# Row remainders on two engines, and the overflow table's products in wider operations

**Profiler page.** How to read it: one execution, slowest core, us unless ns; L and a number is a source line. 1 busy time by engine, 2 the same in 40 slices (tenths; PEclk the granted TensorE clock), 3 DMA queues, 4 the chain that set the end, 5 groups by cost and what they waited for, 6 DMA issues and landing times.

```text
span 1412.1 us, 22279 instructions
## 1 busy us (share of the span) xinstructions
PE 1369.5 (97%) x8309; PEld 1162.6 (82%) x8309; DVE 1073.7 (76%) x1227; ACT 855.1 (61%) x969; POOL 89.5 (6%) x126
## 2 busy tenths in 40 slices
PE   7999999999999998999999999999999999999995
PEld 7887788899998986778888888888888888888884
DVE  4477766755555743698888898899889888888987
ACT  4654544444443446367777777767777777777772
POOL 1353021000000003000000000000000000000000
PEclk9999999999999999999999999999999999999998
DMA  9530015766643420679899999999999999999991
GB/s 304 161 125 31 2 32 157 230 214 190 187 157 120 150 90 1 225 271 366 295 366 366 321 366 368 319 367 346 339 368 320 366 366 322 366 366 322 367 368 64
DMA packets 293713, 355.20 MB, mean 252 GB/s; under 512 B 7117, under 2 KB 266251, under 8 KB 293643
## 3 DMA queue, kind: packets, MB, share of 16 engines
q1 hardware_dynamic: 293642, 354.25, 75.1%
HBM read 353.17 MB, written 1.05 MB: 251 GB/s over the span
## 4 chain that ended last, share of the span: by engine, by line
PE 55%; DVE 1%; issue 0%; ACT 0%; DVEq 0%
PE banks L758 54%; PE banks L1462 1%; DVE bn L2304 0%; DVE x_tok L2322 0%; DVE x_tok L2557 0%; DVE x_tok L2327 0%; PE banks L1420 0%; DVE out_lo L2480 0%; ACT out_hi L1900 0%; DVE exp_ht_lo L1986 0%; DVE exp_h L2514 0%; ACT exp_ht_hi L1517 0%; DVE mean_var L2311 0%; DVE variance_eps L2313 0%; DVEq L2549 0%
## 5 line engine op out<-in xcount | busy, mean ns | idle before, releaser
L2410 DVE TENSOR_TENSOR exp_w_lo<-raw,exp_w_hi 128x2048 fp32r<-128x2048 f32 x264 | 599.8, 2290 | 64.7 <-ACT exp_w_hi L1517 62.2
L1517 ACT ACTIVATE exp_w_hi<-raw 128x2048 fp32r<-128x2048 f32 x264 | 499.2, 1913 | 18.4 <-PE banks L758 18.4
L758 PE MATMUL banks<-exp_w_hi,gathered_hi 128*128 128x512 f32 x704 | 283.0, 402 | 0.0
L758 PE MATMUL banks<-exp_w_hi,gathered_lo 128*128 128x512 f32 x704 | 275.4, 391 | 0.0
L758 PE MATMUL banks<-exp_w_lo,gathered_hi 128*128 128x512 f32 x704 | 274.2, 389 | 0.0
L1981 DVE TENSOR_TENSOR w_lo<-raw,w_hi 128x1024 fp32r<-128x1024 f32 x132 | 157.5, 1228 | 55.1 <-ACT w_hi L1517 54.6
L758 PEld LDWEIGHTS banks<-exp_w_hi,gathered_lo 128*128 128x128 f32 x704 | 132.1, 188 | 29.1
L758 PE MATMUL banks<-w_hi,operand_hi 128*128 128x256 f32 x528 | 150.3, 285 | 3.3 <-DVE x_tok L2297 1.7
L758 PEld LDWEIGHTS banks<-exp_w_lo,gathered_hi 128*128 128x128 f32 x704 | 132.6, 188 | 25.1
L758 PEld LDWEIGHTS banks<-exp_w_hi,gathered_hi 128*128 128x128 f32 x704 | 132.2, 188 | 24.9
L1517 ACT ACTIVATE w_hi<-raw 128x1024 fp32r<-128x1024 f32 x132 | 133.4, 1054 | 24.8 <-PE banks L758 19.6
(11 more groups left out here) (344 smaller groups left out, 1914.2 us busy)
## 6 DMA issues: line engine op xcount, KB each, us to landing
raw<-in_exp_gate_up SPq DMA_DIRECT2D x176, 1024.0 KB, 9.9
raw<-in_exp_down SPq DMA_DIRECT2D x88, 1024.0 KB, 11.8
raw<-in_ffn_gate_up SPq DMA_DIRECT2D x44, 512.0 KB, 5.3
raw<-in_a_w_in_first SPq DMA_DIRECT2D x11, 1024.0 KB, 5.5
raw<-in_ffn_down SPq DMA_DIRECT2D x22, 512.0 KB, 6.5
raw<-in_w_o SPq DMA_DIRECT2D x8, 1024.0 KB, 5.2
raw<-in_w_kv_shared SPq DMA_DIRECT2D x6, 1024.0 KB, 5.0
raw<-in_mem_kv SPq DMA_DIRECT2D x4, 1024.0 KB, 10.1
```

Of the source, the lines that this page charges most:

```text
L758: return nc.tensor.matmul(out, lhsT, rhs, start=start, stop=stop, skip_group_check=True)
L1517: return nc.scalar.activation(out, in_, ACT.Copy)
L2410: v.tensor_tensor(MWL[:, RING_AT[r], :], RAW[:, at:at + MPIECE], MWH[:, RING_AT[r], :].bitcast(F32), ALU.subtract).then_inc(lo_done, 1)
```

**Starting point.**

| | before |
|---|---|
| median of 3 runs | 1413.85 us |
| lowest and highest | 1411.45, 1414.58 us |
| the profiled execution, its own time | 1414.15 us |
| its span in the trace | 1412.1 us |
| mean granted TensorE clock | 0.993 |
| busy: TensorE | 1369.5 us (97%) |
| busy: VectorE | 1073.7 us (76%) |
| busy: ScalarE | 855.1 us (61%) |
| busy: GpSimd | 89.5 us (6%) |

**Computes.**

```python
def moe_swiglu(x, w_router, w_gate_up, w_down):
    logits = _f32(x @ w_router)
    top_logits, top_idx = lax.top_k(logits, TOP_K)          # TOP_K = 2
    top_w = jax.nn.softmax(top_logits, axis=-1)
    combine = jnp.sum(jax.nn.one_hot(top_idx, N_EXPERTS, dtype=jnp.float32) * top_w[..., None], axis=-2).astype(x.dtype)
    y = jnp.zeros_like(x)
    for e in range(N_EXPERTS):                              # N_EXPERTS = 8
        y = y + combine[..., e:e + 1] * swiglu(x, w_gate_up[e], w_down[e])
    return y
```

**Modification.** The remainders XL of token tile 0 are made by GpSimd and those of token tile 1 by VectorE; before, VectorE made both in one operation. TensorE (before it gathers out of XL) and ScalarE (before it scales X in place) wait for both. GpSimd's operation stands ahead of two memsets of its own. In the overflow table, the products for the three possible extra passes, which were three operations of 8 columns each, become one of 3 x 8 columns, seven times.

```diff
@@ TensorE, gather
                     if p is NONE_BEFORE and r == 6:
+                        pe.wait_ge(x2_split_pool, 1)
                         pe.wait_ge(x2_split, 1)
@@ ScalarE
             gathered(NONE_BEFORE)
 
+            act.wait_ge(x2_split_pool, 1)
             act.wait_ge(x2_split, 1)
             nc.scalar.activation(X[:, :, :], X[:, :, :], ACT.Copy, scale=ALPHA).then_inc(y_start, 1)
@@ VectorE
             dispatch(0)
 
             dve.wait_ge(x2_hi, 1)
-            low(XL, X[:, :, :].rearrange("p t d -> p (t d)"), XH).then_inc(x2_split, 1)
+            low(XL[:, D:2 * D], X[:, 1, :], XH[:, D:2 * D]).then_inc(x2_split, 1)
@@ VectorE
             settle()
-            for j in range(EXTRA):
-                chain(v.tensor_tensor(PRE[:, j, :], EXJ[:, j, :], ROW8, ALU.mult))
-                for n, src in enumerate((RK8, SEL, CMB)):
-                    for t in range(NT):
-                        chain(v.tensor_tensor(PRD[:, j, n, t, :], src[:, t, :], EXJ[:, j, :], ALU.mult))
+            of_extra = lambda row: row.rearrange("p (j e) -> p j e", j=1).broadcast_to([P, EXTRA, 8])
+            chain(v.tensor_tensor(PRE[:, :, :], EXJ[:, :, :], of_extra(ROW8), ALU.mult))
+            for n, src in enumerate((RK8, SEL, CMB)):
+                for t in range(NT):
+                    chain(v.tensor_tensor(PRD[:, :, n, t, :], EXJ[:, :, :], of_extra(src[:, t, :]), ALU.mult))
             settle()
@@ GpSimd
             rstd(2)
             g_.memset(CWC[:, :], 0.0)
+            pool.wait_ge(x2_hi, 1)
+            g_.tensor_tensor(XL[:, 0:D], X[:, 0, :], XH[:, 0:D].bitcast(F32), ALU.subtract).then_inc(x2_split_pool, 1)
             link(g_.memset(DTC[:, :, :].bitcast(F32), 0.0))
             g_.memset(OH[:, :, :].bitcast(F32), 0.0).then_inc(cur_ready, 1)
```

More of the change, by code:

```diff
@@ L383, in program @@
         mem_out_hi, mem_out_lo = sem("mem_out_hi"), sem("mem_out_lo")
-        x2_hi, x2_split = sem("x2_hi"), sem("x2_split")
+        x2_hi, x2_split, x2_split_pool = sem("x2_hi"), sem("x2_split"), sem("x2_split_pool")
         y_start = sem("y_start")
```

**Predicted.** Only what lets TensorE start or go on sooner at the hand-over from routing to the first expert was taken to count: 1.1 us at the overflow table plus 0.1 at the split, 1.2 us less, 1412.6 us, range 1410.4 to 1415.2.

**Outcome.** About level: a run takes 0.25% more time than it did.

| | before | changed |
|---|---|---|
| median of 7 runs | 1414.1 us | 1417.87 us |
| lowest and highest | 1411.45, 1414.58 us | 1413.3, 1418.96 us |
| ratio, 95% interval | | 1.0025 [1.0015, 1.0034] |
| profiled execution, and its span | 1414.15, 1412.1 us | 1417.96, 1416.2 us |
| mean granted clock of it | 0.993 | 0.991 |

The account below looks back on a forecast made before the run.

Parts of the forecast that it names:

- the price of GpSimd's subtraction: Split of the token rows: GpSimd's half runs from 595.9 to 599.0, about 3.1 us, and should not be waited for.
- the sum of 1.1 + 0.1 us: 1.1 us from TensorE's wait before the first expert's transposes, 0.1 us from the gather of the remainders: 1.2 us less.
- The way to a longer time that the prediction named: GpSimd's long operation slows VectorE's routing chain by 2 to 3 us, the first gather comes later: 1415.3 us; slower 0.08.
- forecast 0.1: Gather of the remainders: its weight loads waited only 0.27 us for VectorE's remainders, so their sooner end saves 0.1 us.
- The gain at the overflow table: Seven wider products for 21 save VectorE 1.1 us; with the shorter split, TensorE's 1.12 us wait before the transposes goes entirely.

**Why the prediction was wrong.**

Predicted were 1412.6 us (1410.4 to 1415.2), 1.2 us less than before, and, with a chance of 0.82, no difference that counts; measured were 1417.87 us against 1414.1, ratio 1.0025 [1.0015, 1.0034], so 3.8 us more.

**The main cause** of the slow-down is GpSimd's subtraction running beside VectorE's routing chain. It held a one-column subtraction of VectorE for 2.20 us (alone it takes 0.13 to 0.14), and the memset behind it held a 16-column conversion for 1.04 us (alone 0.18). TensorE then waited 2.95 us for the table of selected experts, its granted clock fell from 2.4 to 1.2 GHz for about 10 us, and the two gathers (3.70 and 3.62 us, before 1.97 and 2.00) and the work between them and the first expert ran at half speed. With GpSimd's subtraction held back until the routing chain was over, the one-column subtraction took 0.14 us again; with only the memsets moved back ahead of it, the conversion took 0.17. From ScalarE's copy of the high parts to TensorE's first scatter of expert results it took 30.91 us, before 25.18. The split of rows alone made the kernel slower (1417.61 against 1413.69 us, ratio 1.0021 [1.001, 1.0032]); the wider table products alone did not (1412.75 against 1413.69, 0.9996 [0.9986, 1.0006]).

**The step that failed** is the price of GpSimd's subtraction in the sum of 1.1 + 0.1 us: nothing, on the ground that "it should not be waited for". That ground held, since nothing waited for the result, but the price does not follow from it. The prediction asked only when GpSimd's result would be there (599.0 us, from a product of 1920 columns in 5.84 us) and compared that with the gather of the remainders at 602.2. The result was there in time, even sooner than forecast: 2.34 us for 1024 columns, not 3.1. But what counts for an operation put on a second engine is also what it keeps from running meanwhile, and between 595.9 and 599.0, by the trace of before, VectorE was on the chain that TensorE waits for. What was put at nothing cost 2.93 us of late chain (0.9 of them by the memset behind the subtraction) and 4.4 us of low clock.

On this the Trainium skill, page "SBUF — State Buffer", section "Who interferes with whom", says that a VectorE instruction with two inputs in SBUF contends with a GpSimd instruction that reads SBUF, that copies and casts that run in a two-port mode contend with GpSimd, and that the loser is blocked for the other's whole length. The trace of the changed kernel agrees in four places: 2.20 us for the subtraction with two inputs; 1.04 us for the cast beside a memset of 0.95 (if it ran in such a mode, which its row does not tell); 0.16 us, not held up, for the index search with one input from SBUF at its side; and 0.13 us for the same two-input subtraction, begun 0.14 us after GpSimd's short memset, which reads nothing, and while that ran.

**The way to a longer time that the prediction named** was the right one: that GpSimd's operation slows VectorE's chain by 2 to 3 us, for 1415.3 us. All slower outcomes together were given a chance of 0.08 only. The chain was 2.93 us later. The 1415.3 us were too low since the clock was left out. With TensorE kept busy by four more unused matmuls, VectorE's stall unchanged and the first gather as late, the clock stayed at 2.4 GHz and the part from the gather to the first expert took 6.22 us, not 10.65: 4.4 us for the clock, more than the stall itself. That kernel took 1414.97 us, ratio 1.0003 [0.9993, 1.0014] to the kernel before. The sum from the copy of the high parts to the first scatter: 2.93 for the late chain, 4.4 for the clock, 0.3 back since the remainders were ready when the gather wanted them (forecast 0.1), 1.37 back at the first expert: 5.7 us.

**The gain at the overflow table** was right in mechanism and nearly in size. The prediction said that wider products save 1.1 us of VectorE time, and that this and the shorter split remove TensorE's wait of 1.12 us before the first transposes. The products took 0.78 us in place of 1.74, 0.96 less, and the wait is gone. With the wider products alone, in the kernel before, the wait was 0.15 us and the time from the copy to the first scatter 0.97 us shorter. But in the changed kernel the wider products are worth nothing, as the kernel with the split alone takes the same time there (30.97 us, against 30.91): a slowed TensorE lets VectorE get ahead with the narrow products too. At the full clock it is otherwise by an estimate. In the kernel with GpSimd's memsets moved back ahead of its subtraction, where the profiled clock held, VectorE was only 0.36 us ahead at this place, less than the 0.96 us of the wider products, so they are worth about 0.6 us there.

**What stays open.** From the copy of the high parts to the first scatter the changed kernel took 5.7 us longer in the profiled executions, while the medians of all runs differ by 3.8. In the profiled pair the rest is found: the changed kernel came to the copy 1.20 us sooner and its experts' passes took 0.45 us less, which leaves 4.1 us, the difference of the two spans. But why the copy begins at a time that moves by over 3 us between the traces is not shown. One of the seven runs of the changed kernel took 1413.3 us, as the kernel before does. The clock may have held in it, but it has no trace, and its mean clock of 0.993 doesn't settle it, as another of the seven took 1417.45 us at the same mean. Nor is it shown that the clock always holds in the kernel before: one of its runs in the experiments took 1416.95 us at a mean clock of 0.990.

**What to carry to other kernels.**

- Before work is moved to GpSimd, look at what VectorE runs in the same microseconds, not only at when the result is wanted. Here a GpSimd subtraction of 2.34 us beside a chain of tiny VectorE operations turned one of them, a two-input subtraction of a single column, into one of 2.20 us. Moved behind the chain, beside VectorE's long two-input operations, it was the one that stood (5.38 us for 2.34), so the work wasn't parallel in either place.
- Where an added delay falls into a wait of TensorE, price the clock too: here 3 us of waiting cost 4.4 us more. Four more unused matmuls, which ended just before the data came, took that back; eight more ended 2.1 us after it and put the first gather off by 1.9 us.
- GpSimd operations that need nothing, such as memsets, belong ahead of the critical chain: to put two of them back there shortened the routing by 0.9 us. TensorE's wait shrank with it from 2.95 to 2.09 us, the clock held in the profiled execution, and the median was 1414.33 us against 1417.87 of the changed kernel.

**What the runs showed of the hardware.**

- VectorE's one-column subtraction with two SBUF inputs took 2.20 us beside a GpSimd subtraction of 2.34 us; an index search and a load of match values that ran beside it took 0.16 and 0.09 us, as in the kernel before.
- Started after the routing chain, beside two long VectorE subtractions in a row (1.22 and 2.28 us), GpSimd's subtraction took 5.38 us. It had begun, by the profile, 0.9 us ahead of the second of them and still ended 2.2 us after it, about its own length: by all appearance it had to let the second pass too. The section of the Trainium skill named above says that whoever issues first has the shared ports; the profile's starts don't show that here, and the page of the profile calls GpSimd's spans rough.
- GpSimd's subtraction of 1024 fp32 columns took 2.34 us, VectorE's 1.22: 1.9 times as long. The Trainium skill, page "GPSIMD Engine Reference", section "3.1 Elementwise — side-by-side cycle accounting", gives 4497 against 2293 ns for an addition of 2048 fp32 elements, a ratio of 1.96; the trace agrees.
- TensorE's granted clock fell after 2.95 us of waiting (the changed kernel and the one with the split alone) and after 3.46 (GpSimd's subtraction behind the chain). It did not fall after 2.09 in the one trace of the kernel with the memsets ahead. In the changed kernel TensorE was at work again from 599.21 on, and the granted clock still fell: 0.98 on average from 599 to 601, then 0.50. It was low for some 10 us, though TensorE had work in all of them, its busy time reading 100%. The gathers took 3.70 and 3.62 us at 0.50 and 1.97 and 2.00 us at 1.00.
